# Both token blocks in one wavefront per layer instead of one block after the other through all layers

## What was changed

The loop over eight stages becomes a loop over four layers. In a layer the mixer runs over all 17 token tiles in 24 parts, then come 12 output tiles, then the up products of the first block (1024 columns) with the other 5 output tiles between them, the down products of the first block, the up products of the second block (1104 columns), and its down products. The weights of the mixer and of the output product are loaded once a layer, those of the feed-forward part twice. The residual lives in a DRAM tensor `res`; eight tile slots in SBUF are filled from it and written back at each use. History rows of the pooling and the short convolution go through small buffers, and `vb` and `cub` are two deep instead of four. Every second residual add of the output tiles moves from POOL to DVE. In layer 0 the first six tiles are turned by PE.

```diff
-H0 = 32
-NB0 = 1152
-PR1 = 896
-S1 = 912
-NB1 = 976
-NSLOT = 14
-NU = 45
-NBLK = (NB0, NB1)
...
+NSLOT = 12
+NXS = 8
+NT = 17
+HB = 1040
+HS = 2080
+HW = 2144
+NB = 1104
+GAP = 1024
+ZTILES = ((0, 352), (352, 336), (688, 336), (HB, 368), (HB + 368, 368), (HB + 736, 368))
+NPART = 24
+BURST = 12
+TURNED = 6
...
+def parts_of(l):
+
+    if l:
+        return [(ci, j) for ci in range(6) for j in ZORDER]
+    first = [(0, 3), (1, 3), (0, 2), (1, 2), (2, 3), (2, 2), (0, 1), (1, 1), (2, 1), (3, 3), (3, 2), (3, 1),
+             (0, 0), (1, 0), (2, 0), (3, 0)]
+    return first + [(ci, j) for ci in (4, 5) for j in ZORDER]
+
+
+PARTS = [parts_of(l) for l in range(L)]
...
+def ua_post(l, i):
+    return [(l, "o", BURST + i)] if BURST + i < NT else []
+
+
+def ua_late(l, i):
+    return [(l, "o", BURST + i - 1)] if BURST + i <= NT else []
+
+
+def ub_late(l, i):
+    return [(l, "d", 6 + i)] if i < 2 else []
...
+def unit_no(l, kind, i):
+    return l * NU + {"z": 0, "o": 8, "ua": 12, "da": 34, "ub": 45, "db": 67}[kind] + i
+
+
+def unit_source(q):
+
+    l, r = q // NU, q % NU
+    return l, r if r < 45 else r - 33
 
...
+    res_d = nc.dram_tensor("res", [NT, 128, D], F32, kind="Internal").ap()
...
-        vb = take(528, 4)
-        cub = take(514, 4)
...
+        cat_a = take(1024, KT, BF16)
+        vb = take(384, 2)
+        cub = take(370, 2)
+        gcs = take(368, 2)
+        ca = take(368, 2)
+        Tk = take(384, 3)
+        Tfin = take(368, 2)
+        pooled = take(368, 2, BF16)
+        sqc = take(368, 2, BF16)
+        sqp = take(368, 2, BF16)
+        rts = take(736, 2)
+        cat_b_off = R_N - KT * NB // 2
+        assert o <= cat_b_off, (o, cat_b_off)
+        o = cat_b_off
+        cat_b = take(NB, KT, BF16)
...
-            n = len(TILES[u[0] // L])
-            return (P_ADD, u) if u[1] == "o" and u[2] < n - 2 else (D_ADD, u)
...
+            return (P_ADD, u) if u[1] == "o" and u[2] % 2 else (D_ADD, u)
...
+            def out_product(u, k):
+                l, _, t = u
+                a, p = tile_col(t)
+                pairs_of[u] = k
+                own(2 * k, D_POST, u)
+                own(2 * k + 1, D_POST, u)
+                for ci, (za, zn) in enumerate(ZTILES):
+                    if za < a + p and za + zn > a:
+                        for j in range(4):
+                            pe.wait_ge(D_FIN, (l, PART_AT[l][ci, j], 1))
...
+            for l in range(L):
+                for p in range(NPART):
                     for m in range(4):
-                        z_product(s, p, m)
+                        z_product(l, p, m)
                         if p and m == 1:
-                            pool_mix(s, p - 1)
+                            pool_mix(l, p - 1)
                         if p and m == 2:
-                            mean_squares(s, p - 1)
...
+                    if l == 0 and p == 0:
+                        turn(("i", 0, 3), 2)
+                        turn(("i", 0, 4), 3)
+                        turn(("i", 0, 5), 0)
+                out_product((l, "o", 0), 0)
+                pool_mix(l, NPART - 1)
+                out_product((l, "o", 1), 1)
+                mean_squares(l, NPART - 1)
+                out_product((l, "o", 2), 0)
+                out_product((l, "o", 3), 1)
+                k = 2
+                for t in range(4, BURST):
+                    out_product((l, "o", t), k)
+                    k = (k + 1) % 4
+                for i in range(NPAIR):
+                    for t_ in range(2):
+                        ua_pair[l, i, t_] = k
+                        up_product_a(l, i, t_)
+                        k = (k + 1) % 4
+                    for u in ua_post(l, i):
+                        out_product(u, k)
+                        k = (k + 1) % 4
+                for t in range(6):
+                    down_products([(l, "d", t)], [k], False)
+                    k = (k + 1) % 4
+                down_products([(l, "d", 6), (l, "d", 7)], [k, (k + 1) % 4], True)
+                for i in range(NPAIR):
+                    up_product_b(l, i, 0)
+                    up_product_b(l, i, 1)
+                k = 0
+                for t in range(8, 15):
+                    down_products([(l, "d", t)], [k], False)
+                    k = (k + 1) % 4
+                down_products([(l, "d", 15), (l, "d", 16)], [k, (k + 1) % 4], True)
...
+                root((l, "o", 0), "post")
+                add((l, "o", 0))
+                root((l, "o", 1), "post")
+                add((l, "o", 1))
+                root((l, "o", 0), "pre")
+                for t in range(2, BURST):
+                    root((l, "o", t), "post")
+                    add((l, "o", t))
+                    root((l, "o", t - 1), "pre")
+                if l + 1 < L:
+                    pool_mix_in(l + 1)
+                pool.wait_ge(D_FIN, (l, NPART - 1, 1))
+                for i in range(NPAIR):
+                    if i == 15:
+                        pool.wait_ge(O_MM, (l, "o", NT - 1))
+                    gate(l, "a", i)
+                    for u in ua_post(l, i):
+                        root(u, "post")
+                        add(u)
+                    for u in ua_late(l, i):
+                        root(u, "pre")
+                    if i == NT - BURST:
+                        weights(4 + i)
+                    if i >= NT - BURST:
                         weights(1)
-                for t in range(nt):
-                    if t == nt - 2:
-                        weights(11)
-                    root((s, "d", t), "post")
-                    for u in down_norms(s, t):
+                for t in range(6):
+                    root((l, "d", t), "post")
+                    root((l, "d", t), "pre")
+                weights(11)
+                root((l, "d", 6), "post")
+                root((l, "d", 7), "post")
+                for i in range(NPAIR):
+                    gate(l, "b", i)
+                    for u in ub_late(l, i):
                         root(u, "pre")
+                    weights(1)
+                for t in range(8, 15):
+                    root((l, "d", t), "post")
+                    root((l, "d", t), "pre")
+                weights(11)
+                root((l, "d", 15), "post")
...
+            def load_x(k):
+
+                if k >= len(USES):
+                    return
+                u = USES[k]
+                p, x = rows(u), slot_of(u)
+                if k >= NXS:
+                    w = USES[k - NXS]
+                    if w[0] != "i":
+                        sp.wait_ge(X_OUT[x], w)
+                    if not is_final(w):
+                        sp.wait_ge(D_HST, w)
+                src = rows_of(u[2], xp_d, xs_d) if k < 2 * NT else res_d[u[2], 0:p, :]
+                sp.i.dma_start(out=xv[x].ap(0, D, p), in_=src).then_inc(X_IN[x].h, X_IN[x].up(u))
+
+            def store_x(u):
+                p, x = rows(u), slot_of(u)
+                if is_final(u):
+                    sp.wait_ge(D_Y, u)
+                    dst = rows_of(u[2], yp_d, ys_d)
+                else:
+                    sp.wait_ge(*added(u))
+                    dst = res_d[u[2], 0:p, :]
+                sp.i.dma_start(out=dst, in_=xv[x].ap(0, D, p)).then_inc(X_OUT[x].h, X_OUT[x].up(u))
 
             def normed(u):
 
-                x, a, p = tile_of(u)
-                if is_final(u):
-                    bi = u[0] // L
-                    sp.wait_ge(D_Y, u)
-                    sp.i.dma_start(out=x_rows(bi, u[2], yp_d, ys_d), in_=xv[x].ap(0, D, p)).then_inc(
-                        Y_OUT[x].h, Y_OUT[x].up(u))
-                    if bi == 0 and x < 8:
-                        sp.wait_ge(Y_OUT[x], u)
-                        load_x(1, x)
+                if u[0] != "i":
+                    store_x(u)
```

More of the change, by code:

```diff
@@ L197 @@
 NORMS = norm_order()
 NORM_AT = {u: i for i, u in enumerate(NORMS)}
-POSTS = [(s, k, t) for s in range(8) for k in "od" for t in range(len(TILES[s // L]))]
+POSTS = [(l, k, t) for l in range(L) for k in "od" for t in range(NT)]
 POST_AT = {u: i for i, u in enumerate(POSTS)}
+USES = [("i", 0, t) for t in range(NT)] + POSTS
+USE_AT = {u: i for i, u in enumerate(USES)}
 def is_final(u):
-    return u[0] in (3, 7) and u[1] == "d"
-def tile_of(u):
-    return TILES[u[1]][u[2]] if u[0] == "i" else TILES[u[0] // L][u[2]]
@@ L212, in norm_of_column_tile, with slot_of, writer_of_tile @@
-def norm_of_column_tile(s, kind, t):
+    return u[:2] == (L - 1, "d")
+def slot_of(u):
+    return USE_AT[u] % NXS
+def writer_of_tile(l, kind, t):
     if kind == "u":
[L215 to L230, removed]
@@ L233, in parts_of @@
[L233 to L246, removed]
+        return (l, "o", t)
+    return (l - 1, "d", t) if l else ("i", 0, t)
+def unit_no(l, kind, i):
+    return l * NU + {"z": 0, "o": 8, "ua": 12, "da": 34, "ub": 45, "db": 67}[kind] + i
@@ L388, in take, with cat @@
             return vs
[L390 to L397, removed]
-        vb = take(528, 4)
```

(203 more changed lines are left out.)

1005 lines of the change are left out of this document (416 added, 589 removed).

## What the kernel has to compute

```
z = rmsnorm(x, g_pre_mix) @ w_in                  # 1024 -> 2048, columns v | B | C | u
pooled = trailing means of v (windows 2, 4, 8, 16, one per 128 channels) - v
ya = (pooled @ pool_mix, per group) * pool_scale
yb = B * causal_conv3(C * u)
mix = concat(head_rmsnorm(ya), head_rmsnorm(yb)) @ w_out
x = x + rmsnorm(mix, g_post_mix)
up = causal_conv3(rmsnorm(x, g_pre_ffn) @ w_up)   # 1024 -> 2 x 2816
x = x + rmsnorm((silu(up[:2816]) * up[2816:]) @ w_down, g_post_ffn)
...
y = rmsnorm(x, g_final)                           # after 4 layers; states of pool and convs are outputs too
```

## Baseline

| | |
|---|---|
| time, median of 3 | 3381.11 us (3379.6 to 3381.6) |
| profiled execution | 3378.05 us, span 3376.5 us on the slowest core |
| spans of the 8 cores | 3357.4 to 3376.5 us |
| PE busy (matrix products) | 2815.3 us (83%) |
| DVE busy | 1828.0 us (54%) |
| ACT busy | 1320.9 us (39%) |
| POOL busy | 1262.5 us (37%) |
| mean granted TensorE clock | 0.930 of full speed on that core |
| DMA, software queue (weights) | 189.82 MB, 32.9% of 16 engines' span |
| DMA, hardware queue (tiles, gains, x) | 68.85 MB, 9.0% |

### One profiled run, no edit

The page is one execution under the profiler, slowest core; times in us unless marked ns, Lnnn a source line. Parts: engine busy times, 40 slices in busy tenths (PEclk is TensorE's granted clock), DMA queues, the critical chain, the costliest instruction groups (busy, mean ns, idle before and its releaser), DMA issues.

```text
span 3376.5 us, 42470 instructions; the slowest of 8 cores (3357.4 to 3376.5 us)
## 1 busy us (share of the span) xinstructions
PE 2815.3 (83%) x13992; PEld 1375.9 (41%) x13992; DVE 1828.0 (54%) x2109; ACT 1320.9 (39%) x2041; POOL 1262.5 (37%) x1689
## 2 busy tenths in 40 slices
PE   4769998599995999869995698986889878996887
PEld 2435544255452554435542343333333333332333
DVE  2547636476363773547743566355654566455663
ACT  3534326244253441534423444253332533244331
POOL 2344324443244332443423533254333533244331
PEclk9889999799997999989997899998999989998999
DMA  8334335444245342454336344264435343254431
GB/s 167 60 64 76 63 62 88 77 69 69 45 88 94 63 69 37 86 93 81 66 91 133 70 93 69 46 125 79 69 60 94 71 93 64 47 108 92 69 58 47
DMA packets 194182, 261.38 MB, mean 77 GB/s; under 512 B 137520, under 2 KB 138928, under 8 KB 193968
## 3 DMA queue, kind: packets, MB, share of 16 engines
q0 software_dynamic: 52992, 189.82, 32.9%
q1 hardware_dynamic: 140976, 68.85, 9.0%
HBM read 406.88 MB, written 9.29 MB: 123 GB/s over the span
## 4 chain that ended last, share of the span: by engine, by line
PE 54%; DVE 14%; issue 12%; ACT 8%; POOL 7%; DMA 5%; DVEq 0%; POOLq 0%; ACTq 0%; SPq 0%
PE psum_all L539 20%; PE psum_all L566 19%; PE psum_all L485 13%; DVE sb_r L940 9%; ACT sb_r L776 5%; DMA sb_h<-sb_hs 4%; POOL sb_ss L1046 3%; POOL sb_x L1054 3%; DVE sb_tp L857 2%; ACT sb_hs L696 1%; POOL sb_ss L1043 1%; DVE psum_all L930 1%; DVE sb_hs L848 1%; PE psum_all L498 1%; POOL sb_r L1137 1%
## 5 line engine op out<-in xcount | busy, mean ns | idle before, releaser
L566 PE MATMUL psum_all<-sb_h,sb_w 128*128 128x386 bf16 (+3 forms) x7040 | 1324.6, 349 | 295.0 <-DVE sb_r L940 125.5
L940 DVE SCALAR_TENSOR_TENSOR sb_r<-psum_all,sb_vec,sb_r 128x976 f32<-128x976 f32 (+5 forms) x936 | 970.6, 1050 | 445.6 <-ACT sb_r L776 398.9
L566 PEld LDWEIGHTS psum_all<-sb_h,sb_w 128*128 128x128 bf16 x7040 | 686.7, 99 | 933.4 <-issue 390.2
L539 PE MATMUL psum_all<-sb_w,sb_r 128*128 128x512 bf16 (+1 forms) x4080 | 936.8, 391 | 87.0 <-DVE sb_r L902 45.7
L1137 POOL TENSOR_TENSOR sb_r<-sb_r 128x976 bf16<-128x976 f32 (+4 forms) x216 | 435.6, 2017 | 984.5 <-DVE sb_r L940 855.8
L539 PEld LDWEIGHTS psum_all<-sb_w,sb_r 128*128 128x128 bf16 (+1 forms) x4080 | 403.1, 101 | 616.2 <-issue 186.5
L485 PE MATMUL psum_all<-sb_h,sb_w 128*128 128x384 bf16 (+2 forms) x2560 | 517.7, 358 | 65.7 <-DMA sb_h<-sb_hs 24.6
L776 ACT ACTIVATE sb_r<-psum_all,sb_vec 128x976 f32<-128x976 f32 (+5 forms) x468 | 425.6, 925 | 356.0 <-PE psum_all L566 347.9
L857 DVE SCALAR_TENSOR_TENSOR sb_tp<-psum_all,sb_ss,sb_g 128x1024 f32<-128x1024 f32 (+1 forms) x136 | 174.5, 1283 | 438.5 <-POOL sb_ss L1046 438.5
L485 PEld LDWEIGHTS psum_all<-sb_h,sb_w 128*128 128x128 bf16 x2560 | 256.3, 101 | 293.4 <-issue 107.1
L848 DVE SCALAR_TENSOR_TENSOR sb_hs<-sb_x,sb_ss,sb_g 128x1024 bf16<-128x1024 f32 (+1 forms) x128 | 179.9, 1406 | 314.4 <-POOL sb_ss L1046 269.2
(11 more groups left out here) (66 smaller groups left out, 1162.0 us busy)
## 6 DMA issues: line engine op xcount, KB each, us to landing
sb_w<-wts POOLq DMA_DIRECT2D x360, 512.0 KB, 6.7
sb_g<-gains SPq DMA_DIRECT2D x33, 512.0 KB, 8.0
sb_x<-xp SPq DMA_DIRECT2D x16, 512.0 KB, 5.7
yp<-sb_x SPq DMA_DIRECT2D x16, 512.0 KB, 2.7
sb_h<-sb_hs SPq DMA_TRANSPOSE x127, 3.1
sb_pm<-pm POOLq DMA_DIRECT2D x8, 128.0 KB, 14.5
sb_tp<-gains SPq DMA_DIRECT2D x1, 512.0 KB, 14.3
sb_uo<-stf SPq DMA_DIRECT2D x1, 352.0 KB, 6.1
```

Of the source, the lines that this page charges most:

```text
L539: m = pe.i.matmul(bank(2 * k + hf, 0, 512, p), src[kt].ap(a, a + p), w.ap(c0, c0 + 512), start=kt == 0, stop=kt == nk - 1)
L566: m = pe.i.matmul(bank(k, 0, n), w.ap(c0, c0 + 128), hv[kt].ap(H0 + a, H0 + a + n), start=kt == 0, stop=kt == KT - 1)
L940: m = dve.i.scalar_tensor_tensor(d, up_src(pc, 2 - k), vcol(s % L, V_FW + 44 * k + jt), d, ALU.mult, ALU.add)
```

## Forecast, written ahead of the run

The prediction took TensorE to bound the kernel where it is fed. It let idle time fall by about 290 us (160, 70 and 60), added about 90 us from the clock, and predicted 2990 us, range 2900 to 3110.

## Timing with the edit

The edit saved 4.9% of the run time.

| | before | after |
|---|---|---|
| time, median | 3381.36 us | 3211.06 us (runs from 3208.45 to 3232.35) |
| ratio | | 0.951, 95% interval 0.946 to 0.956 |
| span of the slowest core in the profile | 3376.5 us | 3230.8 us |
| recorded products busy on that core | 2815.3 us | 2864.7 us |
| the same, idle | 561 us | 366 us |

The kernel became 5% faster, 170 us; the forecast was 391 us. In the profiled execution of after, cores 4 to 7 had a lower clock (0.939 against 0.959) and took 23 us longer, and executions in which such a drop cost several per cent are left out of every comparison here. So the slowest core, 4, is used where totals are read, and core 0 (span 3204.5 us, clock 0.960) where stages are compared.

What follows compares the result with a forecast made beforehand.

Steps and rivals of the forecast that it cites:

- 230 us of removed waiting between the stages: Between mixer, output tiles and up products: 160 us of waits gone plus 70 us from the slow tile walk.
- 60 at the start and at the change of blocks: Starting the second block in the middle of the run was to save about 60 us of TensorE idle time.
- 90 of clock on top: All products, 2815 us busy: a granted clock of 0.96 instead of 0.93 was to give about 90 us more.
- product stages of unchanged length: Up and down products: the stages were to keep their length, with no matrix work added or removed.
- 160 us of waits ahead of the up products and in the mixer's drain: Waits for last norms, turned tiles and halo, and mixer drains: about 160 of 226 us were to go.
- a slow walk over the tiles: Output tiles, 6.5 us each before: 12 instead of 17 remain, at 5.2 us; 70 us counted for all layers.
- The 5.2 us a tile forecast for after: Output tiles after the change: an estimated 5.2 us each, as half of their adds leave the slow engine.
- The side that was feared: Residual traffic delaying adds and turned tiles, and two-buffer mixer parts waiting for GpSimd: about 3450 us; chance of slower 0.04.

## Looking back

### Why the prediction had the direction and missed the size

**The main cause of the gain.** TensorE no longer stands still for 20 and 23 us ahead of the up products, twice a layer. Before, each block stood alone between mixer and up products, and TensorE had to wait for the norms of its last tiles. Core 1 before, TensorE alone, first block and (last line) second block; start, us, what, wait before it:

```profile
1023.92 26.55 PE L539 MATMUL psum_all<-sb_w,sb_r 128*128 128x512 bf16 x112 [5.68 <-DVE sb_r L902]
1070.13 11.92 PE L566 MATMUL psum_all<-sb_h,sb_w 128*128 128x386 bf16 x64 [19.66 <-DVE sb_tp L857]
1094.63 26.37 PE L566 MATMUL psum_all<-sb_h,sb_w 128*128 128x386 bf16 x144 [12.58 <-DVE sb_r L940]
...
2328.79 11.40 PE L566 MATMUL psum_all<-sb_h,sb_w 128*128 128x512 bf16 x44 [22.45 <-DMA sb_h<-sb_hs]
```

Output tiles up to the first up product took 59.5 + 59.4 us, where 17 tiles need 17 x 3.45 = 59 us, so 60 us a layer were lost: 42 in the two stalls, 11 in the drain of the mixer (L902), the rest in products at the low clock. Some 19 us more were lost in the first block's up products (191.3 us; at the 163.5 ns of a stretch without waits, 138.67 us for 848 products, 1056 take 172.7), 12.6 of them in the wait for taps of the third line. After, the mixer runs over all tiles first, and the up products of the first block find turned tiles. Output tiles and these up products take 247.8 us of which TensorE needs 59 + 154.5, so 34 us are lost instead of 79, a gain of 45 us a layer. With one such stall a layer put back, in a variant that has all output tiles ahead, the kernel took 3223 to 3226 us instead of 3174. The other stall of the layer was not put back; what its loss gave is read from the trace alone. The mixer gave 7 us a layer and the down products 9, which no run took apart. In all 815.8 us a layer became 775.6, 161 us for four layers.

**The main cause of the miss.** The forecast of 391 us was built from 230 us of removed waiting between the stages, 60 at the start and at the change of blocks, and 90 of clock on top, with product stages of unchanged length. All stages together brought 161 us, the start 8, and the clock nothing on top. The clock is the largest single miss; at the junctions the forecast took waits for time; and nothing was set down for the longer start and the slower product stages. (The three terms add up to 380 us, a time of 3001, and not to the 391 of the forecast.)

**Junctions: forecast about 230 us, about 180 came (45 a layer).** The prediction took 160 us of waits ahead of the up products and in the mixer's drain as gone, and 70 us of a slow walk over the tiles beside them. The walk is no second loss. The adds lay 6.5 us apart, but the first line above shows TensorE doing 7 tiles in 26.6 us, 3.8 us each: it ran ahead of the norms and waited for the last of them in the stall. Besides the stalls these stretches lose 11 us a layer to the drain of the mixer and about 6 to the low clock, and none to the walk. So the walk was counted in the stalls and once more by itself. The 5.2 us a tile forecast for after was right: the adds on the chain lie 10.2 us apart for two tiles.

```profile
1064.98 2.35 POOL sb_x L1095
1075.21 2.34 POOL sb_x L1095
1085.44 2.34 POOL sb_x L1095
```

This is the chain of core 4 after, start, us, what; only every second tile is added by POOL. What also failed is the step from a wait to time. While TensorE waited before, DVE, ACT and POOL were ending the norms. Fed at once, it meets the same engines, and its first products wait for their taps and for PSUM: a stall of 24.4 us, put back, cost only 13 us a layer. The tiles between the up products made it worse. A step with a tile took 13.5 us (67.5 us for five), where its up products and the tile need TensorE about 10.5 (7.0 and 3.45). The likely reason is that the norms and the taps follow each other in the program order of three engines; no run took that apart. With all output tiles ahead instead, the kernel was about 33 us faster. "Perfetto Trace Analysis" in the Trainium skill (Optimization Strategy) says of regimes with different busiest engines that performance "may be improved by interleaving those regimes". Here the merging into one layer is of that kind and gained, but the fine interleaving of tiles and products lost 9 us a layer; the measurement decides.

**The product stages did not keep their length.** The prediction let them. The second block's up products went from 170.0 to 205.6 us a layer, and the gap behind them from 1.1 to 8.6. Most of the rise is width, 1104 columns instead of 976: with the ring described next taken out of both kernels they still went from 147.0 to 174.3 us, 27 of the 36. The rest is this ring, which the prediction did not look at. DVE writes the sample state into PSUM, ACT taps, DVE adds two taps, and only then comes to the next state. After, core 0, in order of time (start, us, engine, line, what, idle before and releaser):

```profile
1400.44 0.15 DVE L966 COPY psum_all<-sb_uo 128x2 f32<-128x2 f32 x1
...
1400.67 3.92 PE L637 MATMUL psum_all<-sb_h,sb_w 128*128 128x370 bf16 x24 [0.43 <-DVE sb_r L976]
...
1400.76 1.17 ACT L792 ACTIVATE sb_r<-psum_all,sb_vec 128x1104 f32<-128x1104 f32 x1
1402.04 1.37 DVE L972 SCALAR_TENSOR_TENSOR sb_r<-psum_all,sb_vec,sb_r 128x1104 f32<-128x1104 f32 x1 [1.44 <-ACT sb_r L792]
...
1403.51 1.37 DVE L976 SCALAR_TENSOR_TENSOR sb_r<-psum_all,sb_vec,sb_r 128x1104 f32<-128x1104 f32 x1
1404.80 0.15 DVE L966 COPY psum_all<-sb_uo 128x2 f32<-128x2 f32 x1
```

The turn takes 4.36 us here and the products 3.92. DVE is idle for 1.44 us of it, waiting for ACT, and TensorE for 0.43 us, waiting for DVE: neither is full. Before, the same turn took 3.98 us with 3.46 of products. With the state written by ACT the changed kernel took 3067 us. But the kernel before fell to 3255 us by the same edit. So the ring is a large loss, 125 us before and about 140 us after, and a small part of the miss. This row of the kernel before stood in the view that the prediction read, and no term of its sum takes it up:

```profile
PE psum_all L566 <- DVE sb_r L940: 125.5, 128, 12.6
```

**The clock: forecast 90 us on top, at most 25 came, inside the stages' 161.** The prediction multiplied the rise of the mean clock with all 2815 us of products. The granted clock did rise, from 0.930 to 0.957 and more on cores 0 to 3, as forecast. Yet TensorE's busy time did not fall: 2807.4 to 2816.7 us on cores 1 to 3, against 2815.3 before. A mean clock of 0.930 means that 0.07 x 3376.5 = 236 us of full speed were not granted; after it is 0.04 x 3205.2 = 128 us (core 2). Laid over TensorE's busy time in the two traces, only 108 and 83 us of these fall on products, which leaves 25 us for the clock to have given. More than half of what was not granted before lay where TensorE did nothing. In the two stretches of output tiles the clock was 0.82 and 0.77 (a mean over 1.2 and 2.4 GHz), and all products in them were busy for 65.5 us a layer, where the tiles need 59 at full speed. So a mean over the span can't be multiplied with the busy time; only the products inside the slow stretches count. Why not even 25 us show in the busy time stays open. "Trainium Kernel Development and Optimization" in the Trainium skill (Performance Expectations) also warns that matmul busy time is a bad metric for the distance to the roofline because matmuls are pipelined. No run here shows the pipelining; what this case shows is that busy time stayed the same while the span fell by 5%.

**The start and the change of blocks: forecast 60 us, 8 came.** Before, the first mixer stage ended at 151.0 us instead of after 80.5, and the change of blocks cost a gap of 25.0 us and a mixer stage of 72.8 instead of 68.1, where 7 us of gap are usual: 93 us over the steady stages. After, the first mixer stage ends at 226.3 us where 141.4 is usual, 85 us over. The long gap is gone, but the first stage now holds the loads and norms of all 17 tiles: the prediction counted what the change of blocks would save and nothing for the longer start.

```profile
0.00:226.30 226.30, 150.97 (x885) 90.33 (x887) 109.42 (x220) 120.81 (x237) 86.83 (x194) 0.86 0.52 110
```

This is core 0 after; before, the start alone was 70 us over its steady stage.

**The side that was feared did not come.** The prediction gave 0.04 to a slower kernel, of about 3450 us, if the residual's traffic held up every norm by 5 us and the mixer's parts, with two buffers instead of four, waited for POOL. (Its prices, 136 norms at 5 us and 96 parts at 1 us, make 776 us and would give 3766.) The residual's stores and loads raise the bytes of the hardware queue from 68.85 to 190.50 MB and its share of the DMA engines from 9.0% to 21.3%. With them left out the kernel took 3207 to 3208 us, against 3208 to 3212 with them. So they are off the path; tiles are fetched six ahead, which may be why. The mixer with two buffers became shorter, 141.4 us instead of 148.6 a layer.

The sum of the misses: 90 us of clock, 52 of the start, 69 at junctions and in longer product stages, and 11 by which the forecast exceeds its own terms, together the 221 us between 2990 and 3211, within rounding.

What stays open: how to hide the 6.5 us that TensorE waits, three times in the run, for the last post-norm between a layer's last down product and the next mixer product, and what a third or fourth pair of buffers in the mixer would give; neither was run.

### What to carry to other kernels

A wait that a change removes is worth its length only if the engines that ended it are idle soon after; ask which engine sets the pace in the same stretch once TensorE is fed. Count a slow chain of norms once: if the product engine runs ahead of it, the whole delay stands in the stall behind, and not in the walk as well. Look for two engines that are both half idle and release each other in turn: here one copy of two columns, moved from one engine to the other, was worth 125 to 140 us, nearly as much as the whole restructuring. Take the price of a low clock from the products that run inside the slow stretches, never from the mean over the span.

### What the hardware showed beyond that

The DMA engines had a mean busy share of 1.02 in the burst of output tiles (239 GB/s), with residual stores, loads and turned tiles together. With the residual left out the share was 0.53 (90 GB/s), the burst took 50.1 us instead of 50.3, and the kernel became at most 5 us shorter. A full DMA row over 50 us is not by itself a bottleneck.
